# Last layer of a four-layer model: gated-delta lanes 55 steps apart instead of 30, and both turns of the inverted 16x16 blocks spread by GpSimd

**Profile.** One profiled execution on the slowest core, in us unless ns is written; L12 is line 12 of the kernel. 1 busy time (PEld: TensorE's weight loads), 2 busy tenths in 40 slices (PEclk: granted clock), 3 DMA queues, 4 the chain that ended last, 5 costly groups with the idle time before them and its releaser, 6 DMA issues.

```text
span 2375.0 us, 30794 instructions
## 1 busy us (share of the span) xinstructions
PE 2351.2 (99%) x11918; PEld 1989.6 (84%) x11918; DVE 1559.7 (66%) x2232; ACT 1246.5 (52%) x2047; POOL 148.8 (6%) x177
## 2 busy tenths in 40 slices
PE   9999999999999999999999999999999999999999
PEld 8888888888888888888899878888888888788787
DVE  5659786886877657575556586555445566777854
ACT  5445674665544444445555455454444358746443
POOL 0000000004900000000000000000000010010100
PEclk9999999999999999999999999999999999999999
DMA  8676759455566554656554556556555565453544
GB/s 269 221 252 218 239 183 253 160 185 188 177 213 204 176 188 161 211 164 200 164 156 134 200 161 198 179 176 193 179 178 169 170 201 160 128 180 105 165 150 142
DMA packets 359774, 436.38 MB, mean 184 GB/s; under 512 B 37638, under 2 KB 250860, under 8 KB 359116
## 3 DMA queue, kind: packets, MB, share of 16 engines
q1 hardware_dynamic: 358284, 427.52, 56.7%
q0 software_dynamic: 1344, 6.89, 0.8%
HBM read 422.64 MB, written 11.58 MB: 183 GB/s over the span
## 4 chain that ended last, share of the span: by engine, by line
PE 90%; DVE 6%; ACT 2%; issue 1%; DMA 0%; SPq 0%; POOL 0%; DVEq 0%; ACTq 0%
PE ps L847 20%; PE ps L849 20%; PE ps L848 20%; PE ps L881 9%; PE ps L880 5%; DVE wlo L2241 2%; PE ps L922 1%; PE ps L1408 1%; ACT whi L1535 1%; PE ps L1131 1%; DVE work L2989 1%; PE ps L1120 1%; PE ps L1184 1%; PE ps L1185 1%; PE ps L1183 1%
## 5 line engine op out<-in xcount | busy, mean ns | idle before, releaser
L2241 DVE TENSOR_TENSOR wlo<-raw,whi 128x1024 fp32r<-128x1024 f32 (+1 forms) x756 | 918.9, 1221 | 583.0 <-ACT whi L1535 580.1
L1535 ACT CAST whi<-raw 128x1024 fp32r<-128x1024 f32 x762 | 787.7, 1040 | 643.9 <-PE ps L849 559.5
L847 PE MATMUL ps<-whi,xx 128*128 128x512 f32 x2316 | 920.2, 397 | 0.3 <-DVE wlo L2241 0.2
L849 PE MATMUL ps<-whi,xx 128*128 128x512 f32 x2316 | 904.3, 390 | 0.0
L848 PE MATMUL ps<-wlo,xx 128*128 128x512 f32 x2316 | 903.3, 390 | 0.0
L849 PEld LDWEIGHTS ps<-whi,xx 128*128 128x128 f32 x2316 | 435.7, 188 | 92.8
L847 PEld LDWEIGHTS ps<-whi,xx 128*128 128x128 f32 x2316 | 436.2, 188 | 86.9 <-DVE wlo L2241 1.0
L848 PEld LDWEIGHTS ps<-wlo,xx 128*128 128x128 f32 x2316 | 436.5, 188 | 86.5
L881 PE MATMUL ps<-xx,whi 128*128 128x512 f32 x1024 | 360.6, 396 | 0.1
L880 PE MATMUL ps<-xx,wlo 128*128 128x256 f32 x960 | 271.8, 283 | 1.5 <-DVE wlo L2241 1.5
L881 PEld LDWEIGHTS ps<-xx,whi 128*128 128x128 f32 x1024 | 191.1, 188 | 42.0 <-issue 0.7
(11 more groups left out here) (478 smaller groups left out, 2101.0 us busy)
## 6 DMA issues: line engine op xcount, KB each, us to landing
raw<-in_dsa_w_in SPq DMA_DIRECT2D x316, 512.0 KB, 4.6
raw<-in_ev_w_in SPq DMA_DIRECT2D x144, 512.0 KB, 4.6
raw<-in_od_w_in SPq DMA_DIRECT2D x96, 512.0 KB, 4.8
raw<-in_mla_w_in SPq DMA_DIRECT2D x48, 512.0 KB, 4.6
raw<-in_dsa_w_out SPq DMA_DIRECT2D x32, 512.0 KB, 4.7
raw<-in_mla_w_out SPq DMA_DIRECT2D x32, 512.0 KB, 4.8
raw<-in_ev_w_out SPq DMA_DIRECT2D x32, 512.0 KB, 4.5
raw<-in_od_w_out SPq DMA_DIRECT2D x32, 512.0 KB, 4.9
```

Source lines behind the costliest of these rows:

```text
L847: pe.matmul(o, xh[:, k, tokens[tb]], hi, start=start and s + l == 0, stop=False)
L849: m = pe.matmul(o, xl[:, k, tokens[tb]], hi, start=False, stop=stop and s + l == 2)
L1535: act.copy(half_of_weights(h)[0][:, :, 0:n] if n > FEW else few_high(h, n), whole_half(raw[:, u % 4, 2 * (h % 2):2 * (h % 2) + 2], n)).the ...
L2241: dve.tensor_tensor(lo[:, :, 0:n] if n > FEW else few_low(h, n), whole_half(raw[:, h // 2 % 4, 2 * (h % 2):2 * (h % 2) + 2], n), hi.bitcas ...
```

**Old kernel.**

| what | value |
|---|---|
| time, median of 3 | 2377.05 us (2376.93 to 2378.91) |
| the profiled execution | 2376.78 us, span 2375.0 us |
| TensorE (PE) busy | 2351.2 us, 99% of the span |
| VectorE (DVE) busy | 1559.7 us, 66% |
| ScalarE (ACT) busy | 1246.5 us, 52% |
| GpSimd (POOL) busy | 148.8 us, 6% |
| chain that ended last | PE 90%, DVE 6%, ACT 2%, issue 1% |
| delta pairs of the last layer | about 2040 us to 2310 us |

**Computes.**

```python
def odd_layer(x, norm_g, w_in, conv_c_w, conv_c_b, gate_w, gate_b, lam, conv_d_w, a_log, dt_bias, onorm_g, w_out):
    proj = rmsnorm(x, norm_g) @ w_in
    xc, zc, qd, kd, vd, zd, a_pre, b_pre = split_cols(proj, OD_SIZES)
    xconv = causal_dwconv(xc.astype(f32), conv_c_w.astype(f32)) + conv_c_b.astype(f32)
    yc = rg_lru(xconv, gate_w, gate_b, lam) * jax.nn.silu(zc.astype(f32))
    qkv = jax.nn.silu(causal_dwconv(jnp.concatenate([qd, kd, vd], axis=-1).astype(f32), conv_d_w.astype(f32)))
...
    od = gated_delta_chunkwise(q, k, v, beta, g)          # 8 heads of 128
    yd = rmsnorm(od, onorm_g).reshape(b, s, W_D) * jax.nn.silu(zd.astype(f32))
    return jnp.concatenate([yc, yd], axis=-1).astype(x.dtype) @ w_out

def gated_delta_chunkwise(q, k, v, beta, g):
...
    a_mat = jnp.where(strict, jnp.einsum('nbhtd,nbhsd->nbhts', kbeta, kc) * gam, 0.0)
    t_inv = lax.linalg.triangular_solve(eye + a_mat, jnp.broadcast_to(eye, a_mat.shape), left_side=True, lower=True, unit_diagonal=True)
```

**Modification.** The lanes' starting steps move: the delta pairs start at 132, 187, 246 and 300 (before 132, 162, 256, 286), and the second lane's recurrent pairs (`lru`) are stretched and start at 48 and 114. A delta pair ends at its step 112 instead of 121: the inversion starts at step 52 (56), the spreading at 67 (74), level 4 at 74 (83). VectorE writes a second, transposed copy of the inverted blocks into `tri`; eight small transfers instead of four bring both back; GpSimd spreads the transposed one to `Mt` and then the plain one to `M`. The four TensorE transposes per pair that made `Mt` out of `M`, and ScalarE's copy of them, are gone. Hunks left out shift further steps by nine in the same way, drop the marks no longer used, and change counts of semaphores.

```diff
-DECAYS_AT, MATRICES_AT, INVERSES_AT = (24, 27, 39, 43), (26, 30, 41, 45), (29, 33, 44, 48)
-INVERSE_AT, EXPAND_AT, MT_AT = 56, 74, 79
+DECAYS_AT, MATRICES_AT, INVERSES_AT = (24, 30, 37, 44), (26, 33, 40, 47), (28, 35, 43, 49)
+INVERSE_AT, EXPAND_AT, MT_AT = 52, 67, 71
...
-    return lambda step: to(step * (4, 5)[lane] // 3)
+    return lambda step: to(step * (4, 6)[lane] // 3)
...
-    lane = [[(0, gates()), (40, lru(0)), (86, lru(2)), (132, delta(0)), (256, delta(2))],
-            [(48, lru(1)), (104, lru(3)), (162, delta(1)), (286, delta(3))],
+    lane = [[(0, gates()), (40, lru(0)), (86, lru(2)), (132, delta(0)), (246, delta(2))],
+            [(48, lru(1)), (114, lru(3)), (187, delta(1)), (300, delta(3))],
...
+                self.back_t = self.Z[:, 3, 0:64].rearrange("p (n c) -> p n c", n=4)
                 self.back = self.Z[:, 2, 0:64].rearrange("p (n c) -> p n c", n=4)
...
                 if u in inverses_at:
                     pair = inverses_at.index(u)
                     v = L3.lane[pair % 2]
-                    sp.wait_ge(*dl_d[pair % 2].at(pair // 2, "r8"))
-                    for n in range(4):
-                        sp.dma_start(v.back[:, n], v.inv[8 * n:8 * n + 8]).then_inc(blocks_back[pair % 2], 16)
+                    sp.wait_ge(*dl_d[pair % 2].at(pair // 2, "xt"))
+                    for source, dst, done in ((v.tri, v.back_t, blocks_back), (v.inv, v.back, blocks_in)):
+                        for n in range(4):
+                            sp.dma_start(dst[:, n], source[8 * n:8 * n + 8]).then_inc(done[pair % 2], 16)
...
-                yield from to(MT_AT)
-                pe.wait_ge(*dg.at(r, "m"))
-                pe.wait_ge(*dd.at(r, "tq0"))
-                for n in range(4):
-                    m = pe.transpose(ps[:, b, n * P:(n + 1) * P], v.M[:, n, :], ident[:, :])
-                m.then_inc(*dp.up("mt"))
-
                 for l in range(4, 7):
-                    yield from to(59 + 6 * l)
-                    pe.wait_ge(*da.at(r, f"mt{l - 1}"))
+                    yield from to(50 + 6 * l)
+                    pe.wait_ge(*(da.at(r, f"mt{l - 1}") if l > 4 else dg.at(r, "mt")))
+                    if l == 4:
+                        pe.wait_ge(*dd.at(r, "tq1"))
                     four_by_four(b, v.AD, v.Mt).then_inc(*dp.up(f"z{l}"))
                     if l > 4:
                         for n in range(4):
                             m = pe.transpose(ps[:, b + 1, n * P:(n + 1) * P], v.Mt[:, n, :], ident[:, :])
                         m.then_inc(*dp.up(f"d{l - 1}"))
-                    yield from to(62 + 6 * l)
+                    yield from to(53 + 6 * l)
                     pe.wait_ge(*dd.at(r, f"z{l}"))
-                    if l > 4:
-                        pe.wait_ge(*da.at(r, f"m{l - 1}"))
+                    pe.wait_ge(*(da.at(r, f"m{l - 1}") if l > 4 else dg.at(r, "m")))
                     four_by_four(b, v.M, v.Z).then_inc(*dp.up(f"t{l}"))
-                yield from to(102)
+                yield from to(93)
                 pe.wait_ge(*da.at(r, "mt6"))
                 for hh in range(2):
                     m = pe.matmul(ps[:, b, hh * P:(hh + 1) * P], v.Mt[:, 2 * hh, :], v.u[:, hh, 0], start=True, stop=True)
                 m.then_inc(*dp.up("u0"))
...
-                yield from to(MT_AT)
-                act.wait_ge(*dp.at(r, "mt"))
-                act.copy(flat(v.Mt), ps[:, b, :]).then_inc(*da.up("mt3"))
                 for l in range(4, 7):
-                    yield from to(62 + 6 * l)
+                    yield from to(53 + 6 * l)
                     act.wait_ge(*dp.at(r, f"t{l}"))
                     act.copy(flat(v.Mt), ps[:, b, :]).then_inc(*da.up(f"mt{l}"))
...
+                dve.wait_ge(*dd.at(r, "r8"))
+                dve.tensor_copy(v.tri, v.inv.rearrange("p i j -> p j i")).then_inc(*dd.up("xt"))
...
-                dve.wait_ge(blocks_in[i], 32 * r + 32)
+                dve.wait_ge(blocks_in[i], 96 * r + 32)
                 yield from inverse_of_blocks(v, r, dd, dg, to)
                 for l in range(4, 7):
-                    yield from to(59 + 6 * l)
+                    yield from to(50 + 6 * l)
                     dve.wait_ge(*dp.at(r, f"z{l}"))
+                    if l == 4:
+                        dve.wait_ge(*dg.at(r, "m"))
                     dve.tensor_tensor(v.Z, ps[:, b, :].rearrange("p (k d) -> p k d", k=4), bc(L3.lev[:, l - 4], 1, 4),
...
                 pool.wait_ge(blocks_back[i], 64 * (r + 1))
                 if not (i or r):
                     pool.wait_ge(*c3_d.at(0, "same16"))
-                pool.tensor_tensor(v.M.rearrange("p n (g c) -> p n g c", c=16), bc(v.back, 2, 8),
-                                   bc(L3.same16.rearrange("p (g c) -> p g c", c=16), 1, 4), ALU.mult).then_inc(*dg.up("m"))
-                yield from to(116)
+                near = bc(L3.same16.rearrange("p (g c) -> p g c", c=16), 1, 4)
+                pool.tensor_tensor(v.Mt.rearrange("p n (g c) -> p n g c", c=16), bc(v.back_t, 2, 8), near, ALU.mult).then_inc(*dg.up("mt"))
+                pool.wait_ge(blocks_in[i], 96 * (r + 1))
+                pool.tensor_tensor(v.M.rearrange("p n (g c) -> p n g c", c=16), bc(v.back, 2, 8), near, ALU.mult).then_inc(*dg.up("m"))
```

More of the change, by code:

```diff
@@ L344, in build_program @@
         rg_g = [marks(f"rg_g{i}", "pad") for i in range(2)]
-        dl_a = [marks(f"dl_a{i}", "cp0 cp1 q0 k0 cp2 v0 thq thk sq thv ex ext mt3 mt4 m4 mt5 m5 mt6 osq")
+        dl_a = [marks(f"dl_a{i}", "cp0 cp1 q0 k0 cp2 v0 thq thk sq thv ex ext mt4 m4 mt5 m5 mt6 osq")
                 for i in range(2)]
@@ L349, in build_program @@
         matrix = [nc.dram_tensor(f"delta_matrix{pair}", [4, P + 1, P], F32).ap() for pair in range(4)]
-        dl_g = [marks(f"dl_g{i}", "pad pow diag clear unit m opow") for i in range(2)]
-        dl_p = [marks(f"dl_p{i}", "turn*3 ss kk vt qk0 qk1 mt z4 t4 z5 d4 t5 z6 d5 t6 u0 a10 u1 o")
+        dl_g = [marks(f"dl_g{i}", "pad pow diag clear unit mt m opow") for i in range(2)]
+        dl_p = [marks(f"dl_p{i}", "turn*3 ss kk vt qk0 qk1 z4 t4 z5 d4 t5 z6 d5 t6 u0 a10 u1 o")
                 for i in range(2)]
         dl_d = [marks(f"dl_d{i}", "q1 q2 qc k1 k2 kc sq v1 v2 sk vc sv ksq qeps eps td e rb c2 nc2 rq u ad tq0 tq1 "
-                      "ng r1 p2 r2 p3 r3 n4 b4 x4 r4 n8 b8 x8 r8 z4 z5 z6 u0 a10 u1 od osum omean on fin") for i in range(2)]
+                      "ng r1 p2 r2 p3 r3 n4 b4 x4 r4 n8 b8 x8 r8 xt z4 z5 z6 u0 a10 u1 od osum omean on fin") for i in range(2)]
         def by_token(v):
@@ L774, in sync @@
                     sp.dma_start(m[:, 0:P].rearrange("n t s -> t n s"), v.AD).then_inc(blocks_in[pair % 2], 16)
-                    sp.wait_ge(blocks_in[pair % 2], 32 * r + 16)
+                    sp.wait_ge(blocks_in[pair % 2], 96 * r + 16)
                     sp.wait_ge(*dl_a[pair % 2].at(r, "ext"))
@@ L1468, in delta @@
                 m.then_inc(*dp.up("u0"))
-                yield from to(105)
+                yield from to(96)
                 pe.wait_ge(*dd.at(r, "u0"))
@@ L1473, in delta @@
                 m.then_inc(*dp.up("a10"))
-                yield from to(108)
+                yield from to(99)
                 pe.wait_ge(*dd.at(r, "a10"))
@@ L1478, in delta @@
                 m.then_inc(*dp.up("u1"))
-                yield from to(113)
+                yield from to(104)
                 pe.wait_ge(*dd.at(r, "u1"))
@@ L1487, in delta @@
                 m.then_inc(*dp.up("o"))
-                yield from to(121)
+                yield from to(112)
             def delta_gates():
@@ L2155, in delta @@
                     if l < 6:
-                        yield from to(64 + 6 * l)
+                        yield from to(55 + 6 * l)
                         act.wait_ge(*dp.at(r, f"d{l}"))
                         act.copy(flat(v.M), ps[:, b + 1, :]).then_inc(*da.up(f"m{l}"))
-                yield from to(115)
+                yield from to(106)
                 act.wait_ge(*dd.at(r, "od"))
                 act.activation(v.B, v.Z, ACT.Square).then_inc(*da.up("osq"))
-                yield from to(121)
+                yield from to(112)
             def delta_gates():
@@ L3171, in delta @@
                                   ALU.mult).then_inc(*dd.up("od"))
-                yield from to(116)
+                yield from to(107)
                 dve.wait_ge(*da.at(r, "osq"))
@@ L3176, in delta @@
                 dve.tensor_scalar(sc[:, 28:32], sc[:, 24:28], 1.0 / P, EPS, ALU.mult, ALU.add).then_inc(*dd.up("omean"))
-                yield from to(119)
+                yield from to(110)
                 dve.wait_ge(*dg.at(r, "opow"))
                 dve.tensor_tensor(v.Z, v.Z, bc(sc[:, 28:32], 2, P), ALU.mult).then_inc(*dd.up("on"))
-                yield from to(120)
+                yield from to(111)
                 dve.wait_ge(*dd.at(r, "on"))
@@ L3413, in delta @@
                 yield from to(45)
-                pool.wait_ge(blocks_in[i], 32 * r + 16)
```

(1 more changed line is left out.)

**After the run.** About level: a run takes 0.14% more time than it did.

The changed kernel takes 2380.47 us (median of 20, 2378.64 to 2382.78) against 2377.06 us (median of 20, 2375.08 to 2378.91): ratio 1.0014, 95% interval 1.0008 to 1.0021. It is 3.4 us slower, by 0.14%, where a gain of 13.3 us was forecast.

What follows compares the result with a forecast made beforehand. TensorE, busy 99% of the span, sets the end: 7.5 + 1.5 (waits) + 3.5 (clock) + 1.8 (transposes) = 14.3 us, less 1 us for new waits, so 2377 - 13.3 gives 2363.7 us, range 2357 to 2372 us.

Steps and rivals of the forecast that it cites:

- 7.5 us of the 9.9 us ahead of the key products go, and 1.5 us of the 3.6: Last layer: of TensorE's waits for VectorE, 7.5 us before key products and 1.5 us in recurrent pairs would go.
- 1 us for new short waits in front of level 4: Deduction of 1 us from the summed gain, for new short TensorE waits ahead of level 4.
- VectorE's heavy half of one pair would fall on the light half of the other: With 55 steps between lanes, VectorE's heavy work around key products would meet the other lane's levels and outputs.
- 3.5 us of the clock's 5.1 us come back: Three slices after TensorE stops ran at clock 0.83, costing 5.1 us; 3.5 us should go with the stops.
- 1.8 us of transposes: Sixteen TensorE transposes go; four hold TensorE 0.44 us, so 1.8 us in all would be saved.
- the second spreading free while in time: GpSimd's second spreading was taken to be off the path, at no cost, while it is in time.
- The way to the other side: VectorE's level-4 product waits for both spreadings, stopping TensorE some 3 us per pair: 2385 us; slower by over 0.2%, 0.06.
- A slower kernel: Outcome slower by over 0.2%, given chance 0.06; within 0.2% had 0.10.
- the 8.8 us: Time after the last reduction's start at which TensorE came to the transposes before the change; both spreadings expected at 9.3 us.

**Why the prediction was wrong, where it was, and what set the time.**

**The main cause.** TensorE's stops did not go, they moved. In the kernel before TensorE stood still 14.1 us in the last layer, nearly all of it for VectorE: 9.9 us ahead of the key products, 3.6 us in the recurrent pairs, the rest small. The changed kernel has 15.1 us, of which 10.5 us stand in front of the products of levels 4 to 6, either for GpSimd's first spreading (5.0 us, L3424) or for VectorE's own product at such a level (5.5 us, L3150). The granted clock below its full value cost 8.6 us, against 5.1 us before, with four stops of 2 us and more instead of three. So +1.0 us of stops, +3.5 us of clock and -1.8 us of transposes give +2.7 us; 3.4 us were measured. It is the lanes' new spacing that brings the stops at level 4: with the new spacing and the shorter pair but the blocks turned by TensorE as before, 10.8 us stood there; with the shorter pair in the old spacing 2.0 us; with the turned blocks in the old order none.

**Where the stops come from.** VectorE has stretches in which its own order leaves it no idle time: in the changed kernel it is busy 9.96 of 10 us in the slice from 2080 us and 9.93 in the one from 2200 us, where the first and the third pair's level 4 wait. With the low parts of the last layer's weights computed for only half of each tile, which takes 0.54 us off VectorE per weight half (1.23 to 0.69 us) and changes no order, the kernel before lost 8.5 of its 14.1 us of stops and the whole 5.1 us of its lowered clock and took 2362.7 us, 14 us less. The changed kernel lost 6.0 of 15.1 us and took 2366.8 us, 13.7 us less. So with less load on VectorE most of the stops go in the old order, and a good part in the new one.

**What is particular to the new order.** Even with that lighter VectorE 6.4 us of stops stayed in front of the level products. The chain there is: inversion, copy, trip back, spreading. In the changed kernel the first spreading was done 6.0 to 7.0 us and the second 8.3 to 8.7 us after the inversion's last reduction. TensorE arrived at level 4 6.6, 6.6, 2.2 and 5.8 us after it, for the four pairs; in the kernel before it arrived at the transposes, its first use of the blocks, 8.1 to 10.5 us after it, and the one spreading was done after 5.3 to 6.4 us. The order of before thus had slack there and the new one has almost none.

Three things took it, as the two traces have them. First, TensorE has less to do in between. From the inversion's start to the first use of the blocks lie nearly as many steps (22 instead of 23) and as many products with the streamed weights (62 to 67 instead of 57 to 69), but it took TensorE 16.2 to 16.6 us in the first three pairs instead of 19.0 to 22.3 us. In the old spacing it also had some 4 us (first pair) to 7 us (second pair) of the other lane's products there, 32 level products with 4.2 us of busy time among them for the second and the fourth pair, and for the first and the third stops of 1.6 and 3.3 us; in the new spacing these three pairs have only 12 transposes with 1.7 us there, and the third a stop of 1.1 us. So the spacing that parts the lanes' heavy work on VectorE also takes away the work of TensorE that covered the trip back. Second, VectorE's own level-4 product, which needs both spreadings, comes 22 steps after the inversion's start instead of 27. Third, the inversions of the third and fourth pair took 14.3 and 15.0 us instead of 10.9 and 11.8 us, with a gated piece (products of 1.2 and 1.4 us that put a gate on a finished part of the output) among their operations; 4.4 of the 6.4 us that stayed with the lighter VectorE are waits for the first spreading of these two pairs. That the gated pieces alone would explain the longer inversions was not tried. The spacing shows in a pair of runs, too: with the short pair and TensorE's transposes in both, TensorE arrived at the transposes 5.2 to 7.0 us after the inversion's last reduction in the old spacing and 0.2 to 4.7 us after it in the new one.

**Step by step.**

- "7.5 us of the 9.9 us ahead of the key products go, and 1.5 us of the 3.6": right in kind, too careful in size; 9.7 us and all of the 3.6 us went from those places.
- "1 us for new short waits in front of level 4": this is the step that failed. They measured 10.5 us, and 4.4 us more came at other products. The forecast reasoned that with 55 steps between the lanes VectorE's heavy half of one pair would fall on the light half of the other. But beside that heavy half the other lane has its inversion and three levels, each of which sends TensorE through VectorE and back, and the convolution's steps came right in front of them in VectorE's fixed order. With the spacing and the shorter pair alone, blocks turned by TensorE as before, the kernel had 10.4 us in front of the transposes that open level 4 and took 2378.4 us.
- "3.5 us of the clock's 5.1 us come back": the sign was wrong, 3.5 us were added. In both traces the slices below the full clock go with the stops of 2 us and more, and there were four of them instead of three, one of 4.1 us.
- "1.8 us of transposes": the sixteen transposes are gone, but in the time they do not show. With the turned blocks alone, in the old order, the ratio was 1.0000 (0.9991 to 1.0010, where 1.8 us would be 0.9992), with 1.0 us more of stops and 1.7 us more of lowered clock. The prediction called the second spreading free while in time; leaving it out of the changed kernel brought the ratio from 1.0014 to 0.9996, of which the traces account for a part.
- The way to the other side was named at the right place, with a mechanism that was half right: both spreadings done 9.3 us after the last reduction's start (measured: 9.0 to 9.4 us), so that VectorE's level-4 product waits for them and holds up the weight splits behind it. It did wait so for the fourth pair (1.25 us). For the first pair the product came at 2091.1, 3.9 us after both spreadings were done, because taps and weight splits stood in front of it. And for the third it was TensorE that waited 4.1 us, for the first spreading. The way was priced at 2385 us with half of the old stops left; in the run nearly all of the old ones went, and the new ones in front of the level products took 10.5 us, where it had 12 us. A slower kernel was given only a small chance, though by the same figures the second spreading ended later (9.3 us) than TensorE arrived (8.8 us). And the 8.8 us came from the first pair of the old order, in which TensorE's own stop of 1.6 us at the other lane's key products lay in between; without it, 7.2 us were left, and in the changed kernel it was 7.2 us for that pair.

**VectorE beside GpSimd.** While GpSimd spread the first pair's blocks twice (2083.35 to 2087.22), four taps (the steps of the other lane's convolution) took VectorE 3.78 us instead of 1.66 to 1.79 us; with only one spreading in that place the same four took 2.68 us. So each spreading cost them about 1 us, and over the first three pairs the taps lost some 5 us in this way. The Trainium skill, "SBUF — State Buffer", section "Who interferes with whom", says that a VectorE instruction with two SBUF inputs contends with a GpSimd instruction that reads SBUF. A tap has two SBUF inputs, and the trace agrees, with some 2 us lost on these four. In the kernel before the spreading of the first pair met VectorE operations with an input from PSUM: four of them took 1.12 us there and 1.11 to 1.12 us where nothing ran on GpSimd.

**Other orders.** The shorter pair alone in the old spacing took 2384.5 us, with 18.4 us of stops and only 2.0 us of them before the level products. The changed kernel with level 4 and all behind it four steps later cut the waits for the first spreading from 5.0 to 1.3 us and raised those for VectorE's level product from 5.5 to 10.5 us; it took 2379.1 us. Leaving two of the convolution's steps nearly out in the last three pairs took the changed kernel to 2373.6 us, with 8.8 us still in front of the level products.

**What stays open.** How the stops in front of level 4 divide between VectorE's load and the chain's length: what half the low parts take away is what that much less load is worth, not a share. The new spacing was never run with the old, longer pair. And whether an order exists that keeps the 55 steps, places the gated pieces outside the inversions and leaves level 4 its old distance was not tried.

**What to carry to other kernels.**

- When an engine stops for a side chain, ask whether the releasing engine is overloaded there or merely placed badly. Busy shares near 10 of 10 us in the slices in front of the stops mean that a new order may only move them (the six orders run here had 14.1 to 18.4 us of stops); less work on that engine (0.54 us less per weight half was worth 14 us here) is what takes them away.
- Before steps are taken out between a producer and its consumer, or the work around them is moved, read the slack from the trace as the time from the producer's end to the consumer's arrival, and take off what the consumer's own stops and the other lane's work in between add to it: those 8.1 to 10.5 us shrank to 2.2 to 6.6 us once the order changed and both were elsewhere.
- Weigh a stop with the clock behind it: here 14.1 us of stops came with 5.1 us of lowered clock, and 15.1 us with 8.6 us.

**What the runs showed of the hardware that was not expected.**

VectorE's taps beside GpSimd's spreading, from the changed kernel's answer for that line (durations in ns, min/median/max):

```profile
L2982 DVE SCALAR_TENSOR_TENSOR work<-work,vec x96: 464/477/1565, 1959.8 to 2216.8; 128x256 f32<-128x256 f32 x96
```

An instruction with a median of 0.48 us took up to 1.57 us; in the kernel before the longest was 0.86 us. The spreading itself, the same 128x512 operation each time, took 1.27 to 2.37 us in the changed kernel. A second set of four small transfers added little to the trip: in the changed kernel GpSimd's wait for it between the spreadings was 0.22, 1.09, 0.76 and 0.89 us.
